# A two-block forward pass on one core: a gather in split fp32r, half of the Fourier columns, modulation in smaller steps, and norms regrouped

## The chip, the cores and the metric

One Trainium2 chip, one core of it. The time is device microseconds (us) of one execution of the whole program, inputs and outputs in HBM. Engines by the profile's names: PE (TensorE matmul), PEld (its weight load), DVE (VectorE), ACT (ScalarE), POOL (GpSimd), SP (SyncE, which here only issues DMAs).

## The reference, cut to what matters

Two blocks follow each other on 256 tokens of 1024 values, everything in fp32.

```python
def first_block(x, mem, ...):
    x = x + parallel_mixer(rms_norm(x, g_mix), w_in, ...)          # mLSTM in two directions, gMLP
    x = x + memory_cross_attention(rms_norm(x, g_xattn), rms_norm(mem, g_mem), w_q, w_kv, w_o)
    x = x + hier_moe(rms_norm(x, g_moe), ...)                      # 32 experts, two per token
    return rms_norm(x, g_final)

def _layer(x, xc, c, c_ctx, ...):                                  # second block: two of these
    shift, scale, gate = split(silu(c) @ w_mod + b_mod, 3)         # the modulation; also from c_ctx
    h = rms_norm(x, norm_g) * (1 + scale) + shift                  # hc likewise from the context xc
    # h @ w_in is cut into attention, Fourier, convolution and pooling branches
    y = real(fft2(u_f over tokens and over 64 channels)) @ w_fourier
    return x + gate * (concat(branches) @ w_out), xc + ...         # the context only in the first layer
```

In the experts' part each token's row is copied to two places of a list that is sorted by expert, each expert takes its rows through silu(x Wg) * (x Wu) times Wd, and the weighted results are added up.

## The kernel before, in words

Activations stand with channels on the partitions: X[:, 0] is the stream, X[:, 1] the context, H their normed forms, 8 tiles of 128 channels by 256 tokens. Weights come in 2 MB pieces into a ring of five slots (ring) and, for the context's work, in 1 MB pieces into two halves (cw); SP issues every load in a fixed order as soon as a matmul group that used the slot last is done (load, line 530; context_loads_up_to, line 568). The program is written engine by engine. ORDER (line 53) lists all groups of matmuls in the order in which PE runs them, with the engine that empties each PSUM bank ("a" ACT, "v" DVE); from it come the bank of each group and all waits (full, emptied, lines 453 and 459).

- Start: x is turned (turn_tokens, line 646), vec1 too, squared and summed (ss1, norm_sum, line 656: DVE adds the eight tiles of squares to two, PE sums them over the partitions with a matrix of ones), then the memory is turned, then come qk0 and qk1, the first half MBs of the first weight.
- A norm is a chain over three engines: DVE squares and adds (squares, line 1792), PE sums, ACT takes the root (root, line 1423), DVE takes the reciprocal and multiplies eight tiles (norm, line 1800; modulated_norm, line 1821), and PE's next projection waits for the tiles one by one (tile_ready, line 664).
- The modulation of the second block (line 766) is work that depends on little else. Each of 2 x 6 chunks is one group mr of eight matmuls and, one chunk later, one group mt of four turnings. It is laid where PE would wait: 3 + 1 chunks around the mixer's end, one behind ss3, one in the softmax, one behind ss4, three behind the router's turned tokens (hk), two ahead of the gather (lines 846 to 1083).
- The router runs on DVE from lg (line 2029) to P_ready (line 2097). The gather (line 1087) is a matmul of the tokens hk with a matrix Pm of zeros and ones, 8 groups xs of 2 matmuls.
- Expert loop (line 1137): per expert gate and up (16 matmuls in two column halves), turnings, down (8 matmuls), turnings. In the holes of that loop PE does one step after another of the first layer's context branch (context, line 896; a step is mostly four matmuls). plan_context (line 90) deals the steps of CX_UNITS to the 65 holes; EARLY_STEPS of them are done ahead of the loop.
- Between the blocks (lines 1190 to 1256): results are turned and added up (co), ss5 and the norm with g_final, then 0ss and the modulated norm of layer 0, with the context's last output group cxw3 (four steps) between. Then two layers (line 1225). A Fourier branch is four matmuls with 256 cosines and 256 sines (group B), four with the channel transform (yf), and w_fourier (wf), which DVE multiplies with the gate (line 2350). Layer 1 begins with 1ss and then cxk1, four context steps.
- POOL issues small loads at the start (line 614) and computes nothing.

Of the kernel before, what the change touches and what calls it, by code (L numbers as in the profile page):

```python
# [41 lines left out]
DFT0, CD0, POOL0, ROPE0 = 0, 1024, 1280, 1280 + 2048  # L42
# [8 lines left out]
NORMS = ["ss1", "ss2", "ss3", "ss4", "ss5", "0ss", "1ss"]  # L51
SQ_BASE = {name: n for n, name in enumerate(NORMS)}
# [4 lines left out]
ORDER += [(f"mem{g}", "a") for g in range(4)] + [("qk0", "a"), ("qk1", "a"), ("ss2", "a")]  # L57
# [8 lines left out]
def modulation_groups(L, c0, c1):  # L66

    names = []
    for c in range(c0, c1):
        names += [f"mr{L}{c}"] + ([f"mt{L}{c - 1}"] if c else [])  # L70
    return names + ([f"mt{L}5"] if c1 == 6 else [])
# [6 lines left out]
ORDER += [(n, "a") for n in modulation_groups(0, 0, 3)]  # L78
ORDER += [(f"yT{g}", "v") for g in range(4)] + [(n, "a") for n in modulation_groups(0, 3, 4)]
ORDER += [(f"wo{g}", "v") for g in range(4)] + [("ss3", "a")] + [(n, "a") for n in modulation_groups(0, 4, 5)]  # L80
ORDER += [(f"xq{g}", "a") for g in range(4)] + [(f"S{g}", "a") for g in range(4)]
ORDER += [(n, "a") for n in modulation_groups(0, 5, 6)]
ORDER += [(f"pT{h}", "a") for h in range(4)] + [(f"xo{h}", "a") for h in range(4)]
ORDER += [(f"xw{g}", "v") for g in range(4)] + [("ss4", "a")] + [(n, "a") for n in modulation_groups(1, 0, 1)]
ORDER += [("lg", "v")] + [(f"hk{g}", "a") for g in range(4)] + [(n, "a") for n in modulation_groups(1, 1, 4)]
ORDER += [("pos", "v"), ("start", "v"), ("cxq", "ca")] + [(n, "a") for n in modulation_groups(1, 4, 6)]
# [13 lines left out]
EARLY_STEPS = 7  # L100
# [47 lines left out]
for L in range(2):  # L148
    ORDER += [("cxw3", "cv"), ("0ss", "a"), ("c1ss", "a")] if L == 0 else [("1ss", "a"), ("cxk1", "a")]
    ORDER += [(f"{L}qkv0", "a"), (f"{L}qkv1", "a"), (f"{L}za", "a"), (f"{L}uf", "a"), (f"{L}zc", "a")]  # L150
# [4 lines left out]
    ORDER += [(f"{L}B0", "a"), (f"{L}B1", "a"), (f"{L}dT", "a")] + [(f"{L}xP{g}", "a") for g in range(4)]  # L155
# [7 lines left out]
def place_in_banks():  # L163
# [3 lines left out]
    for n, (name, who) in enumerate(ORDER):  # L167
        if who in ("ca", "cv"):
            b, cx = 5 + cx % 3, cx + 1
        else:  # L170
# [16 lines left out]
def first_and_second_block(nc, t):  # L187
# [19 lines left out]
    before += mod_chunks(0, 4, 5)  # L207
    before += [(f"wq{i}", [(0, rows(t["w_q_x"][0], 512 * i, 512))], f"xq{2 * i + 1}") for i in range(2)]
    before += mod_chunks(0, 5, 6)
    before += [(f"wox{i}", [(0, rows(t["w_o_x"][0], 512 * i, 512))], f"xw{2 * i + 1}") for i in range(2)]  # L210
    before += mod_chunks(1, 0, 6)
# [44 lines left out]
    with ExitStack() as ctx:  # L256
# [10 lines left out]
        AR = 14368  # L267
        ar = sb("ar", [P, AR])
# [85 lines left out]
        Pw = view(3072, 1024, t=2, a=512)  # L354
        xs = view(4096, 8 * AP_, k=8, a=AP_)
# [27 lines left out]
        B2 = mrow  # L383
        yf2 = view(13824, 512, k=2, s=256)
        dT2 = view(3072, 512, k=2, s=256)
        sqx = view(8704, 2048, k=8, s=256)

# [9 lines left out]
        cxB = mr.rearrange("p (i n) -> p i n", i=2)  # L397
        cxyf = mr[:, 0:512].rearrange("p (k s) -> p k s", k=2)
        cxdT = mr[:, 512:1024].rearrange("p (k s) -> p k s", k=2)
        cxtp = mr[:, 0:512].rearrange("p (k s) -> p k s", k=2)  # L400
# [7 lines left out]
        mod_read = sem("mod_read")  # L408
        cx_conv, c1_sq, c1_ready = sem("cx_conv"), sem("c1_sq"), sem("c1_ready")
# [7 lines left out]
        csq_ready = sem("csq_ready")  # L417
        ld_first = sem("ld_first")
# [201 lines left out]


        @block.tensor
        def _(pe):
# [32 lines left out]
            def norm_sum(name, sq):  # L656

                b = group(name)
                pe.wait_ge(sq_ready, SQ_BASE[name] + 1)
# [106 lines left out]
            def modulation(L, c0, c1):  # L766
# [19 lines left out]
                if c1 == 6:  # L786
                    turned(5)
# [1640 lines left out]
```

## Time and profile before

| | |
|---|---|
| median of 3 runs | 1201.42 us (1199.23 to 1203.49) |
| profiled execution | 1202.06 us, its span 1200.3 us |
| mean granted clock of PE | 0.979 of full speed |
| busy: PE, PEld, DVE, ACT, POOL | 1127.3, 709.0, 326.2, 207.2, 18.4 us |
| moved by DMA | 321.79 MB, mean 268 GB/s |

The span runs from the first to the last instruction. An fp32 matmul shows as two records. Matmuls are pipelined and their ends are modelled, so records overlap a little, and a time per record is best taken from a long row, its length by its count. Where all matmuls come from one helper they have one line (634; turnings 637), and a place is found by its time and its tiles.

### The profile page before, as it was taken

How to read it: one execution, taken by the hardware profiler on the slowest of the kernel's cores; microseconds unless marked ns; L12 is line 12 of the kernel's file. 1: busy time of each engine (PE TensorE's matmuls, PEld its weight loads, DVE VectorE, ACT ScalarE, POOL GpSimd, SP SyncE). 2: the span in 40 equal slices, each digit the busy share in tenths (PEclk: the TensorE clock that was granted, in tenths of full speed). 3: DMA queues.
4: the chain of work that ended last, by engine and by line, in shares of the span. 5: the costliest groups of instructions: out<-in, count | busy, mean ns of one | idle time of the engine just before them, and what ended most of it. 6: DMA issues, size and time to landing. Idle time of an engine off the chain costs nothing.

```text
span 1200.3 us, 12550 instructions
## 1 busy us (share of the span) xinstructions
PE 1127.3 (94%) x5235; PEld 709.0 (59%) x5235; DVE 326.2 (27%) x717; ACT 207.2 (17%) x399; POOL 18.4 (2%) x38
## 2 busy tenths in 40 slices
PE   5999999999899999998999989999887999999998
PEld 4855756788754444443444444434455687868777
DVE  5530246322342110121111101121127514233231
ACT  2112232003032210122111111101120113101230
POOL 3200000000000000000000000000000000000000
PEclk9999999999999999999999989999998999999999
DMA  9965436843574999999999999999981254323300
GB/s 303 225 221 172 172 131 216 290 157 123 210 310 193 422 420 419 419 423 428 420 428 419 427 411 427 420 419 418 418 302 50 84 195 141 105 70 139 140 1 35
DMA packets 84731, 321.79 MB, mean 268 GB/s; under 512 B 6510, under 2 KB 28082, under 8 KB 72002
## 3 DMA queue, kind: packets, MB, share of 16 engines
q1 hardware_dynamic: 83136, 318.73, 67.8%
q0 software_dynamic: 1232, 1.46, 1.0%
q8 instruction: 44, 0.72, 0.2%
q10 hardware_dynamic: 306, 0.77, 0.2%
q14 instruction: 13, 0.11, 0.0%
HBM read 319.90 MB, written 1.05 MB: 267 GB/s over the span
## 4 chain that ended last, share of the span: by engine, by line
PE 90%; DVE 3%; DMA 3%; issue 2%; ACT 1%; SPq 0%; ACTq 0%; DVEq 0%
PE bank L634 84%; PE bank L637 6%; DMA ar<-in_mem_dram 2%; DMA cw<-in_w_in_dram 2%; DVE ar L1774 1%; DVE X L1782 0%; DVE H L1774 0%; DVE rs L1802 0%; DVE ar L1782 0%; DVE X L1774 0%; ACT ar L1525 0%; DVE sm L2013 0%; ACT ar L1418 0%; DVE rs L2264 0%; ACT sd L1418 0%
## 5 line engine op out<-in xcount | busy, mean ns | idle before, releaser
L634 PE MATMUL bank<-ring,ar 128*64 128x512 f32 (+1 forms) x1584 | 358.1, 599 | 24.7 <-issue 24.5
L634 PEld LDWEIGHTS bank<-ring,ar 128*64 128x64 f32 x1584 | 122.8, 139 | 242.1 <-issue 238.5
L1418 ACT ACTIVATE ar<-bank 128x512 f32<-128x512 f32 x165 | 97.1, 610 | 637.5 <-PE bank L634 583.7
L634 PE MATMUL bank<-H,ring 128*128 128x256 f32 x832 | 183.1, 380 | 0.0
L634 PEld LDWEIGHTS bank<-H,ring 128*128 128x128 f32 x832 | 157.7, 190 | 26.9 <-ACT ar L1418 3.0
L634 PE MATMUL bank<-ring,H 128*128 128x512 f32 (+1 forms) x384 | 142.4, 530 | 1.4 <-DVE H L1778 1.4
L634 PE MATMUL bank<-ar,ring 128*128 128x256 f32 x528 | 115.3, 379 | 0.0
L634 PEld LDWEIGHTS bank<-ring,H 128*128 128x128 f32 x384 | 73.7, 193 | 66.5 <-issue 61.4
L2111 DVE COPY ar<-bank 128x512 f32 x32 | 22.1, 692 | 334.0 <-PE bank L637 334.0
L634 PEld LDWEIGHTS bank<-ar,ring 128*128 128x128 f32 x528 | 99.8, 190 | 14.1 <-issue 0.8
L634 PE MATMUL bank<-H,cw 128*128 128x256 f32 x352 | 84.8, 386 | 4.9 <-DMA cw<-in_w_in_dram 4.9
L637 PEld LDWEIGHTS bank<-c,ar 128*128 128x128 f32 x483 | 57.9, 147 | 48.6 <-issue 39.6
L637 PE MATMUL bank<-c,ar 128*128 128x128 f32 x483 | 71.8, 288 | 15.7 <-DMA ar<-in_x_dram 8.8
L634 PEld LDWEIGHTS bank<-H,cw 128*128 128x128 f32 x352 | 64.8, 193 | 13.3 <-DMA cw<-in_w_in_dram 5.1
L634 PE MATMUL bank<-ar 128*128 128x256 f32 (+3 forms) x240 | 52.1, 388 | 1.6 <-ACT ar L1418 1.6
L1774 DVE TENSOR_TENSOR ar<-ar,bank 128x256 f32<-128x256 f32 (+1 forms) x40 | 19.0, 475 | 102.1 <-ACT ar L1654 69.4
L634 PEld LDWEIGHTS bank<-ar 128*128 128x128 f32 (+1 forms) x240 | 37.9, 183 | 13.7 <-issue 7.2
L634 PE MATMUL bank<-cw,H 128*128 128x256 f32 x160 | 37.1, 381 | 0.0
L634 PEld LDWEIGHTS bank<-cw,H 128*128 128x128 f32 x160 | 29.5, 190 | 4.9 <-issue 1.3
L2316 DVE TENSOR_REDUCE sm<-bank 128x1 f32<-128x512 f32 x16 | 11.0, 685 | 64.5 <-PE bank L634 64.5
L1418 ACT ACTIVATE sd<-bank,sm 128x256 f32<-128x256 f32 x9 | 4.3, 473 | 130.7 <-PE bank L634 130.7
L2106 DVE COPY ar<-ar 128x512 f32 x32 | 13.7, 428 | 45.6 <-ACT ar L1418 21.3
(227 smaller groups left out, 585.6 us busy)
## 6 DMA issues: line engine op xcount, KB each, us to landing
ring<-in_w_gate_dram SPq DMA_DIRECT2D x32, 2048.0 KB, 16.9
ring<-in_w_up_dram SPq DMA_DIRECT2D x32, 2048.0 KB, 15.5
ring<-in_w_down_dram SPq DMA_DIRECT2D x32, 2048.0 KB, 12.4
ring<-in_w_in_dram SPq DMA_DIRECT2D x15, 2048.0 KB, 12.0
ring<-in_w_mod_dram SPq DMA_DIRECT2D x12, 2048.0 KB, 7.9
ring<-in_w_out_dram SPq DMA_DIRECT2D x6, 2048.0 KB, 8.0
cw<-in_w_in_dram SPq DMA_DIRECT2D x12, 1024.0 KB, 14.1
ring<-in_w_kv_x_dram SPq DMA_DIRECT2D x4, 2048.0 KB, 8.9
```

The lines of the kernel that those rows point to most:

```text
L634: last[0] = pe.matmul(o, lhsT, rhs, start=start, stop=stop)
L637: last[0] = pe.transpose(o, a, ident[0:a.shape[0], 0:a.shape[0]])
L1418: act.activation(dst, src, func, **kw).then_inc(drains[ORDER[INDEX[name]][1]], 1)
L1774: return dve.tensor_tensor(o, a, b, op)
L2106: dve.tensor_copy(xe[:, e % 2], xs[:, :, bass.ds(starts[e], C)]).then_inc(x_ready, 1)
L2111: taken(dve.tensor_copy(o, b[:, :].rearrange("p (j h c) -> p h j c", j=4, h=2)))
L2316: link(dve.tensor_reduce(m, b[:, :], AX.X, ALU.max))
```

## The change

- Gather: POOL parts hk into a high part in fp32r (hkh) and the rest (hkl), once ACT has emptied it; PE runs four fp32r matmuls per group instead of two in fp32.
- Fourier: only cosines 0 to 128 and sines 1 to 127 are multiplied (256 columns in all), one group B instead of two, yf in two parts without adding; DVE makes the sums and differences that the mirrored columns need (mirrored).
- Modulation: the same 24 groups, dealt one by one instead of in chunks: 5, 2, then 1 ahead of ss3 and 2 behind, 3 in the softmax, 1 ahead of ss4 and 3 behind, 4 behind hk, 3 ahead of the gather. The loads of chunks 0.5 and 1.0 move one place forward.
- Memory: turned behind qk0. ss1 is summed by PE over all eight tiles.
- Norms between the blocks: one sum, weighted with g_final^2 + eps, gives the first layer's norm directly from the sum of both blocks (gain0); the stream itself is normed with g_final behind it, from a sum of its own (s1s; squares by ACT, adds by POOL). cxw3's four steps: two ahead of ss5, two behind. c1ss behind the projection qkv. Of cxk1's steps two go ahead of 1ss. EARLY_STEPS goes from 7 to 5.

```diff
-DFT0, CD0, POOL0, ROPE0 = 0, 1024, 1280, 1280 + 2048
+DFT0, CD0, POOL0, ROPE0 = 0, 512, 768, 768 + 2048
+HALF = S // 2 + 1
...
-ORDER += [(f"mem{g}", "a") for g in range(4)] + [("qk0", "a"), ("qk1", "a"), ("ss2", "a")]
+ORDER += [("qk0", "a")] + [(f"mem{g}", "a") for g in range(4)] + [("qk1", "a"), ("ss2", "a")]
...
+ORDER += next_modulation(5) + [(f"yT{g}", "v") for g in range(4)] + next_modulation(2)
+ORDER += [(f"wo{g}", "v") for g in range(4)] + next_modulation(1) + [("ss3", "a")] + next_modulation(2)
...
+ORDER += [(f"xw{g}", "v") for g in range(4)] + next_modulation(1) + [("ss4", "a")] + next_modulation(3)
+ORDER += [("lg", "v")] + [(f"hk{g}", "a") for g in range(4)] + next_modulation(4)
+ORDER += [("pos", "v"), ("start", "v"), ("cxq", "ca")] + next_modulation(3)
...
-EARLY_STEPS = 7
+EARLY_STEPS = 5
...
@@ POOL
+            for tt in range(TT):
+                emptied(gp, f"hk{2 * tt + 1}")
+                for c in range(2):
+                    n = slice(c * 512, c * 512 + 512)
+                    gp.tensor_copy(hkh[:, tt, n], hk[:, tt, n]).then_inc(hk_high, 1)
+                    gp.wait_ge(hk_high, 2 * tt + c + 1)
+                    gp.tensor_tensor(hkl[:, tt, n], hk[:, tt, n], hkh[:, tt, n], ALU.subtract).then_inc(hk_low, 1)
+            for g in range(1, 4):
+                gp.wait_ge(s1_square, g + 1)
...
+                gp.tensor_tensor(sq1[:, 0:2], sq1[:, 0:2], sq1[:, 2 * g:2 * g + 2], ALU.add).then_inc(s1_part, 1)
@@ PE
+                if name == "ss1":
+                    for k in range(KT):
+                        if k % 2 == 0:
+                            pe.wait_ge(sq_ready, k // 2 + 1)
+                        mm(b[:, 0:S], ones, sq[:, k], k == 0, k == KT - 1)
...
+            modulation_fill(1)
             norm_sum("ss3", H[:, 0])
-            modulation(0, 4, 5)
+            modulation_fill(2)
...
+            modulation_fill(1)
             norm_sum("ss4", H[:, 0])
-            modulation(1, 0, 1)
+            modulation_fill(3)
...
-            modulation(1, 1, 4)
+            modulation_fill(4)
...
-            context_fill(4)
-            modulation(1, 4, 6)
+            context_fill(2)
+            modulation_fill(3)
...
+            pe.wait_ge(hk_low, 4)
...
-                    mm(b[:, :], hk[:, tt, k * P:k * P + P], Pm[:, tt, :], tt == 0, tt == 1)
+                    mm(b[:, :], hkh[:, tt, k * P:k * P + P], Pmr[:, tt, :], tt == 0, False)
+                    mm(b[:, :], hkl[:, tt, k * P:k * P + P], Pmr[:, tt, :], False, tt == 1)
...
+            context_fill(2)
             norm_sum("ss5", sqx)
...
-                    context_fill(4)
-                    norm_sum("0ss", sqx)
-                    b = group("c1ss")
-                    pe.wait_ge(c1_sq, 1)
+                    context_fill(2)
+                    pe.wait_ge(s1_part, 3)
+                    b = group("s1s")
                     for k in range(2):
-                        mm(b[:, 0:S], ones, H[:, 1, k], k == 0, k == 1)
+                        mm(b[:, 0:S], ones, sq1[:, k], k == 0, k == 1)
                     filled()
                 else:
+                    context_fill(2)
                     norm_sum("1ss", H[:, 0])
-                    context_fill(4)
+                    context_fill(2)
...
+                b = group(f"{L}B")
                 for i in range(2):
-                    b = group(f"{L}B{i}")
                     for tt in range(TT):
-                        mm(b[:, :], uf[:, tt, i * P:i * P + P], dft[:, tt, :], tt == 0, tt == 1)
+                        mm(b[:, i * S:i * S + S], uf[:, tt, i * P:i * P + P], dft[:, tt, :], tt == 0, tt == 1)
...
-                    mm(b[:, i * S:i * S + S], cc[:, CD0:CD0 + P], B2[:, i, 0:S], True, False)
-                    mm(b[:, i * S:i * S + S], cc[:, CD0 + P:CD0 + 2 * P], B2[:, i, S:2 * S], False, True)
+                    mm(b[:, i * S:i * S + HALF], cc[:, CD0:CD0 + P], B2[:, i, 0:HALF])
+                    mm(b[:, i * S + HALF:i * S + S], cc[:, CD0 + P:CD0 + 2 * P], B2[:, i, HALF:S])
@@ ACT
-            root("ss5")
+            for g in range(4):
+                emptied(act, f"co{g}")
+                act.activation(flat(sq1[:, 2 * g:2 * g + 2]), flat(X[:, 0, 2 * g:2 * g + 2]), ACT.Square)\
+                    .then_inc(s1_square, 1)
+            root("ss5", sm[:, 1144:1145])
+            take("s1s", sd[:, 1], lambda b: b[:, 0:S], ACT.Sqrt, scale=1.0 / D, bias=eps[:, 0:1])
@@ DVE
+            def mirrored(o, b, room):
+                even = b[:, :].rearrange("p (k s) -> p k s", k=2)[:, :, 0:HALF]
+                odd = b[:, :].rearrange("p (k s) -> p k s", k=2)[:, :, HALF:S]
+                up_, down_ = room[:, :, 0:HALF - 2], room[:, :, HALF:S]
+                link(dve.tensor_copy(down_, odd))
+                tt_(up_, even[:, :, 1:HALF - 1], down_, ALU.add)
+                link(tt_(down_, even[:, :, 1:HALF - 1], down_, ALU.subtract))
+                tt_(o[:, :, 1:HALF - 1], o[:, :, 1:HALF - 1], up_, ALU.mult)
+                tt_(o[:, :, S - 1:HALF - 1:-1], o[:, :, S - 1:HALF - 1:-1], down_, ALU.mult)
+                return tt_(o[:, :, 0:HALF:HALF - 1], o[:, :, 0:HALF:HALF - 1], even[:, :, 0:HALF:HALF - 1], ALU.mult)
...
-            residual("co", sqx)
-            norm("ss5", X[:, 0], X[:, 0], lambda k: v1(V_GFIN, k))
             for g in range(4):
-                squares(X[:, 0], sqx, g)
-            context_residual(3)
+                b = full(dve, f"co{g}")
+                v = X[:, 0, 2 * g:2 * g + 2].rearrange("p k s -> p (k s)")
+                taken(tt_(v, v, b[:, :], ALU.add))
+                for k in (2 * g, 2 * g + 1):
+                    ins = stt(sqx[:, k], X[:, 0, k], weight[:, k:k + 1], X[:, 0, k], ALU.mult, ALU.mult)
...
-                modulated_norm(L, 0, h_ready)
+                modulated_norm(L, 0, h_ready, None if L else gain0)
+                if L == 0:
+                    emptied(dve, "s1s")
+                    link(dve.reciprocal(rs[:, 1], sd[:, 1]))
+                    for k in range(KT):
+                        ins = stt(X[:, 0, k], X[:, 0, k], v1(V_GFIN, k), rs[:, 1], ALU.mult, ALU.mult)
+                    link(ins)
+                    context_residual(3)
...
-                taken(tt_(pair(oT[:, 0:2]), pair(oT[:, 0:2]), b[:, :], ALU.mult))
+                taken(mirrored(oT[:, 0:2], b, yf2))
```

## Rows read from the trace of the kernel before

**Rows 1.** The page's first part: busy us, share of the span, instructions.
```profile
PE 1127.3 (94%) x5235; PEld 709.0 (59%) x5235; DVE 326.2 (27%) x717; ACT 207.2 (17%) x399; POOL 18.4 (2%) x38
```

**Rows 2.** Windows: busy us of each engine (count), granted clock, DMA share, GB/s.
```profile
323.10:329.80 6.70, 6.67 (x33) 6.45 (x33) 2.65 (x7) 0.00 (x0) 0.00 (x0) 0.60 0.95 347
680.00:720.00 40.00, 34.63 (x164) 17.41 (x162) 4.46 (x8) 3.96 (x8) 0.00 (x0) 0.92 1.02 417
```

**Rows 3.** Timeline of SP's DMA issues, behind expert 0's gate and up.
```profile
380.29 0.33 SPq L539 DMA_DIRECT2D ring<-in_w_down_dram  x1
```

**Rows 4.** Timeline of PE: start, us, operation, count [idle before <-releaser]; ss4 to expert 0.
```profile
319.00 1.10 PE L634 MATMUL bank<-H,c 128*128 128x256 f32 x4 [2.39 <-DVE H L1774]
320.04 1.92 PE L634 MATMUL bank<-ring,sc 128*32 128x512 f32 x16
323.13 6.83 PE L634 MATMUL bank<-wr,H 128*128 128x36 f32 x32 [1.17 <-DVE H L1782]
...
357.53 13.90 PE L634 MATMUL bank<-ar 128*128 128x512 f32 x32
...
373.17 7.09 PE L634 MATMUL bank<-ring,ar 128*64 128x512 f32 x32
```

**Rows 5.** Timeline of PE at the start: ss1, qk0 with qk1, ss2.
```profile
15.90 2.07 PE L634 MATMUL bank<-H,c 128*128 128x256 f32 x4 [3.25 <-DVE H L1774]
...
23.46 14.26 PE L634 MATMUL bank<-H,ring 128*128 128x256 f32 x64
37.56 1.03 PE L634 MATMUL bank<-ar,c 128*128 128x256 f32 x4
```

**Rows 6.** Timeline of PE: ss3, modulation, xq.
```profile
234.15 1.10 PE L634 MATMUL bank<-H,c 128*128 128x256 f32 x4 [2.39 <-DVE H L1774]
235.18 3.24 PE L634 MATMUL bank<-ring,sc 128*32 128x512 f32 x16
...
239.17 27.79 PE L634 MATMUL bank<-H,ring 128*128 128x256 f32 x128
```

**Rows 7.** Timeline of PE in layer 0: B with pooling, yf, turned weights.
```profile
1011.34 5.58 PE L634 MATMUL bank<-ring,ar 128*128 128x512 f32 x24
...
1018.66 1.89 PE L634 MATMUL bank<-mrow,ring 128*128 128x256 f32 x8
...
1021.25 1.91 PE L637 MATMUL bank<-c,ar 128*128 128x128 f32 x16
```

**Rows 8.** Timeline of DVE: the norm behind ss4, the router's first and last operations.
```profile
322.50 3.26 DVE L1782 SCALAR_TENSOR_TENSOR H<-X,vT,rs 128x256 f32<-128x256 f32 x8
330.07 0.23 DVE L1774 TENSOR_TENSOR sm<-bank,rb 128x72 f32<-128x72 f32 x1 [4.31 <-PE bank L634]
...
344.97 0.19 DVE L2078 COPY sm<-bank 128x32 f32<-128x32 f32 x1 [1.51 <-PE bank L634]
...
349.51 0.75 DVE L1782 SCALAR_TENSOR_TENSOR ar<-c,sm,ar 128x512 f32<-128x512 f32 x1
350.43 0.48 DVE L2097 MEMSET ar<- 128x512 f32 x1 [0.17 <-DVE ar L1782]
```

**Rows 9.** Timeline of the start: a memset of one column on POOL and on DVE.
```profile
0.25 0.10 POOL L2416 MEMSET const-float32-0.0<- 128x1 f32 x1 [0.25 <-issue]
...
2.86 0.06 DVE L1786 MEMSET sm<- 128x1 f32 x1
```

**Rows 10.** Timeline of PE between the blocks: ss5 and layer 0's projection.
```profile
909.94 1.10 PE L634 MATMUL bank<-ar,c 128*128 128x256 f32 x4 [2.40 <-DVE ar L1774]
...
927.65 16.11 PE L634 MATMUL bank<-ring,H 128*128 128x512 f32 x32 [1.44 <-DVE H L1778]
```

**Rows 11.** Timeline of PE: 1ss and layer 1's projection.
```profile
1058.90 1.10 PE L634 MATMUL bank<-H,c 128*128 128x256 f32 x4 [2.58 <-DVE H L1774]
...
1066.74 13.90 PE L634 MATMUL bank<-ring,H 128*128 128x512 f32 x32
```

**Rows 12.** Timeline of DVE: the first finished tile behind 1ss.
```profile
1063.19 0.35 DVE L1778 TENSOR_SCALAR H<-H,mod 128x256 f32<-128x256 f32 x1
```

More of the change, by code:

```diff
@@ L48 @@
 V_NG, V_BMOD, V_C, V_CW2, V_CB2, V_PS, NV2 = 0, 16, 64, 80, 92, 96, 100
-NORMS = ["ss1", "ss2", "ss3", "ss4", "ss5", "0ss", "1ss"]
-SQ_BASE = {name: n for n, name in enumerate(NORMS)}
+NORMS = ["ss1", "ss2", "ss3", "ss4", "ss5", "1ss"]
+SQ_BASE = {name: 3 + n if n else 0 for n, name in enumerate(NORMS)}
 H_BASE = {name: 8 * n for n, name in enumerate(NORMS)}
 ORDER = [(f"x{g}", "a") for g in range(4)] + [("vec1", "v"), ("ss1", "a")]
-ORDER += [(f"mem{g}", "a") for g in range(4)] + [("qk0", "a"), ("qk1", "a"), ("ss2", "a")]
+ORDER += [("qk0", "a")] + [(f"mem{g}", "a") for g in range(4)] + [("qk1", "a"), ("ss2", "a")]
 ORDER += [(f"ctx{g}", "a") for g in range(4)] + [("vec2", "v"), ("qk2", "a"), ("qk3", "a"), ("css", "a")]
@@ L63, with next_modulation @@
 ORDER += [(f"A{j}", "v") for j in range(4)] + [("vm2", "a"), ("vm3", "a")]
[L66 to L71, printed above, removed]
+MODULATION = ["mr00"]
+for c in range(1, 6):
+    MODULATION += [f"mr0{c}", f"mt0{c - 1}"]
+MODULATION += ["mt05", "mr10"]
+for c in range(1, 6):
+    MODULATION += [f"mr1{c}", f"mt1{c - 1}"]
+MODULATION += ["mt15"]
+dealt = [0]
+def next_modulation(n):
+    dealt[0] += n
+    return [(name, "a") for name in MODULATION[dealt[0] - n:dealt[0]]]
 ORDER += [(f"KT{d}", "v") for d in range(2)] + [(f"QK{t}", "v") for t in range(2)]
@@ L169, in place_in_banks @@
             b, cx = 5 + cx % 3, cx + 1
+            if name == "cxw3":
+                b = next(c for c in (b, 5, 6, 7) if c not in (bank["ss5"], at % 8))
         else:
@@ L267, in first_and_second_block @@
         AR = 14368
+        with nc.sbuf_tensor("arR", [P, AR], F32R) as arR:
+            pass
         ar = sb("ar", [P, AR])
@@ L1029, in context @@
                 emptied(pe, "cxpl")
-                for i in range(4):
+                for i in range(3):
                     yield from to_channels_(f"cxw{i}", half_weights(pe, f"cx_w{i}"), cxT)
+                w = half_weights(pe, "cx_w3")
+                b = group("cxw3")
+                for low in (0, 4):
+                    for m in range(2):
+                        for k in range(low, low + 4):
+                            mm(b[:, m * S:m * S + S], w[:, k, m * P:m * P + P], cxT[:, k],
+                               (m, k) == (0, 0), (m, k) == (1, KT - 1))
+                        if (low, m) == (4, 1):
+                            filled("cxw3")
+                        yield
                 pe.wait_ge(c1_ready, 1)
@@ L1261, in _ @@
                         if tt == 0:
-                            tile_ready(f"{L}ss", k)
+                            tile_ready("1ss" if L else "ss5", k)
                         mm(b[:, :], H[:, 0, k, tt * P:tt * P + P], w[:, k, :], k == 0, k == KT - 1)
+                    filled()
+                if L == 0:
+                    pe.wait_ge(c1_sq, 1)
+                    b = group("c1ss")
+                    for k in range(2):
+                        mm(b[:, 0:S], ones, H[:, 1, k], k == 0, k == 1)
                     filled()
@@ L1631, in context @@
                 take_turned(1)
-                for i in range(2):
-                    yield due(f"cxB{i}")
-                    take(f"cxB{i}", cxB[:, i])
+                yield due("cxB")
+                take("cxB", flat(cxB))
                 yield due("cxup")
@@ L1695, in _ @@
                     take_heads(f"{L}qkv{tt}", qkv[:, tt, 0:256], 0, 1)
+                if L == 0:
+                    take("c1ss", sd[:, 1], lambda b: b[:, 0:S], ACT.Sqrt, scale=1.0 / D, bias=eps[:, 0:1])
                 if L == 1:
@@ L1726, in _ @@
                     exps(n_)
-                for i in range(2):
-                    take(f"{L}B{i}", B2[:, i])
+                take(f"{L}B", flat(B2))
                 take(f"{L}dT", flat(dT2))
```

187 lines of the change are left out of this document (106 added, 81 removed), and 2 rows, old and new, of the table CX_UNITS.

## The prediction

> **What bounds the kernel now.** I read the page first, then the windows, then the timeline of each place that the change touches. PE is busy 94% of the span [rows 1], so time is won where PE works less, where it waits, or where its clock is down. But the stages have different limits. In the expert loop the windows show PE at 34.63 of 40 us while the DMA engines are full, at 417 GB/s [rows 2]: that loop ends when its bytes have come, and a matmul taken out of it, or put into it, is worth nothing. Its steady stream starts when expert 0 has read its gate and up weights: the next load is issued at 380.29 us [rows 3], as the 7.09 us of matmuls that begin at 373.17 us are over [rows 4]. So whatever brings expert 0 forward moves the whole loop and all behind it. Before the loop and after it PE is the bound, and there the reader should look for idle PE ahead of each norm (about 2.4 us, while DVE adds and squares) and for the half clock that can follow: of the levels 1.2 and 2.4 GHz a mean of 0.60 of the upper one was granted from 323.1 to 329.8 us, behind the idle stretches ahead of 319.00 and 323.13 us [rows 2, 4].
>
> **The change part by part.** All in times of the profiled execution.
>
> *Memory behind the first projection, first norm summed raw.* Now the sum ss1 runs at 15.90 us on four slow records, the memory is turned, qk0 and qk1 run from 23.46 us, and ss2 comes at 37.56 us [rows 5]. After, ss1 has 16 records (no adds on DVE, so it can start 3 us sooner, right behind the turning of x), qk0 follows, then memory. Sixteen records cost 3.5 us at the 0.22 us of qk0's and 8.3 us at the 0.52 us of the present sum: the sum ends between 16.2 and 21 us, against 17.97 us now. The memory, turned later, costs 1.9 us if the clock is up, half of what it costs with the clock down. The ends are a gain of 2.6 us and a loss of 1.5 us; I take a gain of 0.7 us, near the middle. The memory's evictions move behind qk0's on ACT and its squares on DVE move with them; both are idle there, and qk1 (7 us) covers them up to ss2.
>
> *Half chunks around ss3.* The matmuls of chunk 4 move from behind ss3 into the 2.39 us gap ahead of it; behind it come as many groups as now. The gap costs idle time and then clock: the 16 records at 235.18 us take 3.24 us [rows 6], where the same take 1.92 us at 320.04 us [rows 4]. DVE still sets ss3, at 234.15 us; from a sum to the first matmul on its norm it takes 4.13 us (319.00 to 323.13 us [rows 4]), so xq starts at 238.3 us, not at 239.17 us: 0.9 us. In the softmax stage the three groups are as long as now: nothing, 0.7 us either way in the range.
>
> *Half chunks around ss4, and the routing.* ss4 stays at 319.00 us, since DVE sets it; one matmul group fits into the gap. Its eviction now stands on ACT ahead of the table for the root, which I charge 0.4 us, so the router's matmul lg starts at 323.5 us. Its 32 records took 6.83 us with the clock down [rows 4]. At the 0.12 us of a 128-column record [rows 7] the first half goes at the pace of the norm's eight tiles, 0.41 us each [rows 8], and lg ends at 328.7 us, not 329.8. The 16 turnings behind it take 1.9 us (to 330.6). Then four groups (two of 1.9 us, two turnings of 0.5 us) and 1.0 us of waiting, since the last turning needs an eviction that stands behind the router's second exponential on ACT: 336.4 us. Positions, one context step, starts: 339.6 us. Two context steps (3.5 us; two more went into the expert loop, where DMA hides them) and the last three groups, 3.1 us: 346.2 us. DVE's own chain takes 5.9 us from the copy of the starts (344.97 us) to the end of the last memset (350.91 us) [rows 8], so it is done at 345.6 us. The gather starts at 346.2 us, not at 357.53 us.
>
> *The split on POOL.* Eight operations on 128x512, behind the evictions of hk, are new; no row shows POOL compute on such a tile. Below: DVE's times, 0.48 us for a pass and 0.75 us with two operands [rows 8], 4.9 us in all. Above: POOL's memset of one column takes 0.10 us where DVE's takes 0.06 us [rows 9], so 1.7 times, 8.2 us. They start about 330.3 us, so even the longer ends at 338.5 us: covered, with 8 us to spare. But the same stretch holds DVE's routing, from 330.07 us on [rows 8], and no row shows the two engines reading SBUF at once. The delay lies between 0 and POOL's whole 8.2 us. I take 2.0 us, nearer to 0, since the reductions and the copies from PSUM in that chain have at most one operand in SBUF.
>
> *The gather.* Sixteen fp32 matmuls of 512 columns are 32 records and 13.90 us [rows 4], 0.87 us for each matmul, or 4.1 cycles of 2.4 GHz per column. The change issues 32 matmuls in another format, which no row shows. Ends: four cycles again (27.8 us, a loss of 13.9 us) and one (0.217 us each, 6.95 us). I take one: four is what a product of two values in two parts each needs, and the change hands over values that are already parted. The page "FP8 and Floating Point Precision" of the Trainium skill (TensorE Precision Notes) has true FP32 as four passes and names a reduced-precision read of a 4-byte value; the first agrees with the 4.1 cycles, the second no run here shows, and by it the gather would also take 6.95 us.
>
> Together: the gather runs from 346.2 + 2.0 = 348.2 us to 355.2 us, and expert 0 starts 1.75 us later, as now (15.64 us from start to start, 13.90 of it gather [rows 4]): 356.95 us instead of 373.17 us, **16.2 us**.
>
> *Expert loop.* A Fourier load is 0.26 MB smaller: 0.6 us at 417 GB/s. The halved context matmuls there are worth nothing.
>
> *One weighted sum between the blocks.* Now ss5 starts at 909.94 us behind a 2.40 us gap, a second norm follows, and the projection starts at 927.65 us and takes 16.11 us, its clock partly down [rows 10]. After, two context steps cover the gap and ss5 runs from 911.1 us. From the start of such a sum to the first finished tile it is 4.64 us (1058.90 to 1063.54 us [rows 11, 12]): 915.8 us. PE meanwhile does two more steps (to 915.5) and the new sum s1s (to 916.4); the squares for it run on ACT beside the matmuls of co, its three adds on POOL. The projection starts at 916.4 us, takes 13.90 us as at 1066.74 us [rows 11], and then c1ss takes 0.9 us. That is 11.25 + 2.2 - 0.9, **12.5 us**. New on DVE are a reciprocal, eight products and the last context residual behind the modulated norm, done about 928.3 us, ahead of c1ss at 930.3 us; what they are later than that, PE waits.
>
> *Second layer.* The 2.58 us gap ahead of its sum is filled by two of the four context steps behind it [rows 11]; the sum then starts at 1059.8 us, the tile is there 4.64 us later, at 1064.4 us instead of the projection's 1066.74 us: 2.3 us.
>
> *Half Fourier columns.* Per layer four matmuls at 1011.34 us go from 512 to 256 columns, 8 records from 0.43 to 0.22 us, 1.7 us; the eight records at 1018.66 us go from 256 to 129 or 127 columns, 0.22 to 0.12 us [rows 7], 0.8 us. Two layers: 5.0 us. One product on DVE becomes six operations (about 2.4 us instead of 0.7 us), covered by the attention values on PE (3.5 us) and the first tiles of the output.
>
> Sum: 0.7 + 0.9 + 16.2 + 0.6 + 12.5 + 2.3 + 5.0 = 38.2 us. The profiled execution took 1202.06 us (its span 1200.3), which gives 1163.9 us; the median of the runs shown is 0.64 us below it: **1163 us**.
>
> **The rivals.** *A: POOL and DVE shut each other out* at 330 to 345 us, and PE's clock falls in the wait. Price 8.2 us instead of 2.0, and 2 us for the clock: 1171 us. Against it: the one-operand half of that chain. The page "SBUF — State Buffer" of the Trainium skill (Who interferes with whom) says that a DVE operation with two SBUF inputs and a GpSimd operation that reads SBUF exclude each other for a whole instruction; this rival is what it would do, and no run here shows it.
>
> *B: the other format gains nothing*, at two cycles per column: 13.9 us for the gather, 1170 us; with four cycles 1184 us.
>
> *C: the expert loop doesn't follow*, because its first loads, or those of the modulation ahead of them, come too late. The 17.8 us before the loop are lost: 1181 us. Against it: the load behind the full ring is issued only when expert 0 has read its weights [rows 3].
>
> *D, slower: POOL's split becomes the wait ahead of the gather.* With t us per operation it ends at 330.3 + 8 t. The gather was put at 348.2 us; beyond 386.4 us all 38.2 us are eaten, so it decides from t = 7.0 us. At 8 us: 394.3 us, 46.1 us late, 1209 us. Against it: ten times DVE's time.
>
> *E, better:* no price on POOL, clock up from the first sum: 1159 us.
>
> **How the numbers follow.** Forecast 0.48, A 0.22, B 0.09, C 0.08, D 0.03, E 0.10. The low end, 1153, is E with 5 us for clock that I don't count; the high end, 1179, takes in A and B together. A measurement of this kernel can tell 0.3%, 3.6 us, from no change; all cases but D lie far below that, and 0.02 is left for mishaps that add up to no change: faster 0.95, same 0.02, slower 0.03.
>
> **What would show it.** Right: 32 gather records of about 0.22 us in 7 us; no PE gap over 1 us ahead of ss3, ss4, ss5 and 1ss; lg's records at 0.12 us; expert 0 near 356 us; layer 0's projection about 11 us closer behind co. Wrong: gather records of 0.43 us or more (B); DVE's routing stretched beside POOL's operations (A); PE idle ahead of the gather with POOL still busy (D); expert 0 early but not the loop's end (C).

## The result, and the profile after

After the change the kernel takes 1188.76 us (median of 4 runs, 1186.82 to 1191.72), against 1202.45 us for the kernel before in the same comparison: ratio 0.9902, 95% interval 0.9878 to 0.9926. It is faster by 1%, by 13.7 us and not by the 38 us forecast, and lies 9.8 us above the range's high end. The profiled execution took 1187.02 us (span 1184.8). What is missing is seen at two places, and a little at a third.

**Ahead of the gather.** Timeline of PE in the kernel after the change (columns as in [rows 4]: start, us, operation, count, [idle before <-releaser]); matmuls are now line 666, turnings 669.

```profile
317.21 1.10 PE L666 MATMUL bank<-H,c 128*128 128x256 f32 x4 [0.54 <-DVE H L1846]
...
321.66 5.80 PE L666 MATMUL bank<-wr,H 128*128 128x36 f32 x32 [0.47 <-DVE H L1854]
...
339.22 1.12 PE L669 MATMUL bank<-c,mrow 128*128 128x128 f32 x4 [3.35 <-ACT mrow L1481]
340.13 2.18 PE L666 MATMUL bank<-sm,c 128*128 128x32 f32 x10
...
353.19 7.54 PE L666 MATMUL bank<-arR 128*128 128x512 f32 x32
...
362.48 7.09 PE L666 MATMUL bank<-ring,ar 128*64 128x512 f32 x32
```

Against [rows 4] the 2.39 us gap ahead of ss4 is down to 0.54 us, lg starts 1.5 us sooner, and the gather's 32 records take 7.54 us instead of 13.90. But there is a new wait of 3.35 us at 339.22 us, put down to ACT, and the gather starts at 353.19 us where 348.2 us was forecast (346.6 us with the 0.7 and 0.9 us that were to be won ahead of ss4). Expert 0 starts at 362.48 us: 10.7 us sooner than before, where 0.7 + 0.9 + 16.2 = 17.8 us was forecast. ACT was not the cause: its eviction stands behind an exponential that waits for DVE's choice of experts. Timelines of DVE and then POOL, same kernel:

```profile
331.13 1.30 DVE L1851 TENSOR_SCALAR sm<-sm 128x64 f32<-128x64 f32 x1
...
333.04 0.22 DVE L2117 TENSOR_REDUCE sm<-sm 128x2 f32<-128x64 f32 x1
333.30 1.06 DVE L1846 TENSOR_TENSOR sm<-c,sm 128x64 f32<-128x64 f32 x1
```
```profile
330.40 0.61 POOL L643 CAST arR<-ar 128x512 fp32r<-128x512 f32 x1 [275.41 <-ACT ar L1609]
331.10 1.27 POOL L645 TENSOR_TENSOR arR<-ar,arR 128x512 fp32r<-128x512 f32 x1
332.32 0.60 POOL L643 CAST arR<-ar 128x512 fp32r<-128x512 f32 x1
333.00 1.27 POOL L645 TENSOR_TENSOR arR<-ar,arR 128x512 fp32r<-128x512 f32 x1
```

The reader lays one over the other: the DVE operation that starts at 331.13 us ends at 332.43 us, right after POOL's, which began at 331.10 us; the one at 333.30 us ends at 334.36 us, as POOL's second subtraction does (334.27 us). The TENSOR_REDUCE between them takes its usual 0.22 us. PE's wait then costs clock, as the last of these windows shows (columns as in [rows 2]; the first is the stretch of the turnings behind lg, where the clock was down once already). The ten records at 340.13 us take 2.18 us; in the kernel before they took 1.20 us.

```profile
327.50:331.00 3.50, 3.50 (x20) 3.17 (x23) 2.98 (x14) 2.60 (x3) 0.60 (x1) 0.50 1.02 435
...
336.00:339.20 3.20, 0.00 (x0) 0.00 (x0) 2.89 (x10) 0.72 (x4) 2.09 (x3) 0.98 0.99 425
339.20:346.00 6.80, 6.78 (x26) 5.77 (x26) 0.93 (x5) 0.74 (x3) 0.00 (x0) 0.51 0.83 354
```

**Between the blocks.** Timelines of PE and of DVE, kernel after the change:

```profile
878.30 5.46 PE L669 MATMUL bank<-c,ar 128*128 128x128 f32 x33 [2.47 <-DVE X L1854]
884.87 0.93 PE L669 MATMUL bank<-c,ar 128*128 128x128 f32 x7 [1.12 <-issue]
...
904.27 1.10 PE L666 MATMUL bank<-ar,c 128*128 128x256 f32 x4
905.21 3.62 PE L666 MATMUL bank<-H,cw 128*128 128x256 f32 x16
908.66 1.03 PE L666 MATMUL bank<-ar,c 128*128 128x256 f32 x4
919.08 15.78 PE L666 MATMUL bank<-ring,H 128*128 128x512 f32 x32 [9.40 <-issue]
```
```profile
908.56 0.35 DVE L1850 TENSOR_SCALAR H<-H,mod 128x256 f32<-128x256 f32 x1
...
913.04 1.74 DVE L2366 RECIPROCAL rs<-sd 128x256 f32<-128x256 f32 x1
914.82 3.26 DVE L1854 SCALAR_TENSOR_TENSOR X<-X,vT,rs 128x256 f32<-128x256 f32 x8
918.11 0.88 DVE L1854 SCALAR_TENSOR_TENSOR X<-bank,mod,X 128x256 f32<-128x256 f32 x2
```

The gaps ahead of ss5 and of the second norm [rows 10] are gone, as meant, and the first finished tile of H is there at 908.91 us. But PE then sits idle for 9.40 us. "issue" means that the trace names no releaser. The time names it: the projection starts at 919.08 us, and the last row of DVE, which reads a bank, ends at 918.99 us. It is the context residual of cxw3. The plan of banks gives cxw3 bank 7, and the next user of bank 7 is 0qkv0, layer 0's first projection. Before the change the next user was c1ss.

POOL holds up DVE here too: beside POOL's three adds for s1s, each about 1.3 us, three of DVE's adds on 128x512 take 1.64 us instead of 0.69 us. PE doesn't wait for it: the last of the three ends at 904.12 us, and PE is busy with the two context steps till 904.19 us.

**A third, smaller one** stands in the first two of these PE rows: the 40 turnings behind the expert loop are broken by 1.12 us of "issue". In the kernel before they are one row:

```profile
888.05 4.56 PE L637 MATMUL bank<-c,ar 128*128 128x128 f32 x40 [2.39 <-DVE X L1782]
```

**What came as forecast.** Timelines of PE, kernel after the change: layer 0's Fourier branch, layer 1's norm.

```profile
1003.30 3.87 PE L666 MATMUL bank<-ring,ar 128*128 128x256 f32 x24
...
1008.91 1.06 PE L666 MATMUL bank<-mrow,ring 128*128 128x129 f32 x8
...
1049.03 1.03 PE L666 MATMUL bank<-H,c 128*128 128x256 f32 x4
1049.89 3.62 PE L666 MATMUL bank<-cw,H 128*128 128x256 f32 x16
1053.74 13.97 PE L666 MATMUL bank<-ring,H 128*128 128x512 f32 x32 [0.23 <-DVE H L1850]
```

Against [rows 7] 5.58 and 1.89 us have become 3.87 and 1.06 us, 2.54 us per layer; against [rows 11] the 2.58 us gap ahead of 1ss is gone.

### The profile page after: what moved, and what is told of

It is laid out like the page before. It is cut to its first block, busy times and chain, and to the rows that moved or that the text cites. A ratio compares the mean times of both kernels' runs of the same rounds, so it can differ in the third digit from the quotient of the medians.

```text
span 1184.8 us, 12600 instructions
## 1 busy us (share of the span) xinstructions
PE 1114.2 (94%) x5247; PEld 709.7 (60%) x5247; DVE 332.1 (28%) x730; ACT 207.1 (17%) x399; POOL 29.8 (3%) x49
## 4 chain that ended last, share of the span: by engine, by line
PE 90%; issue 4%; DVE 3%; DMA 2%; ACT 1%; ACTq 0%; DVEq 0%
PE bank L666 85%; PE bank L669 6%; DMA cw<-in_w_in_dram 1%; DMA ar<-in_x_dram 1%; DVE sm L1846 1%; DVE rs L1875 0%; DVE ar L1846 0%; DVE ar L1854 0%; ACT ar L1481 0%; DVE H L1854 0%; DVE sm L1851 0%; ACT sd L1481 0%; ACT mrow L1481 0%; DVE X L1854 0%; DVE rs L2362 0%
## 5 line engine op out<-in xcount | busy, mean ns | idle before, releaser
L1481 ACT ACTIVATE ar<-bank 128x512 f32<-128x512 f32 x161 | 93.5, 598 | 641.6 <-PE bank L666 593.7
L1846 DVE TENSOR_TENSOR ar<-ar,bank 128x256 f32<-128x256 f32 (+2 forms) x40 | 17.9, 448 | 84.4 <-ACT ar L1721 59.7
L666 PE MATMUL bank<-ar 128*128 128x256 f32 (+2 forms) x208 | 38.2, 356 | 1.6 <-ACT ar L1481 1.6
L666 PEld LDWEIGHTS bank<-ar 128*128 128x128 f32 (+1 forms) x208 | 31.9, 182 | 6.5 <-ACT ar L1481 2.2
L1481 ACT ACTIVATE mrow<-bank 128x512 f32<-128x512 f32 x17 | 10.0, 593 | 88.9 <-PE bank L666 88.8
L1846 DVE TENSOR_TENSOR X<-X,bank 128x512 f32<-128x512 f32 x12 | 8.3, 688 | 59.8 <-PE bank L666 59.8
## 6 DMA issues: line engine op xcount, KB each, us to landing
ring<-in_w_up_dram SPq DMA_DIRECT2D x32, 2048.0 KB, 16.4
ring<-in_w_down_dram SPq DMA_DIRECT2D x32, 2048.0 KB, 12.5
```

The costliest lines, as they stand in the source:

```text
L666: last[0] = pe.matmul(o, lhsT, rhs, start=start, stop=stop)
L1481: act.activation(dst, src, func, **kw).then_inc(drains[ORDER[INDEX[name]][1]], 1)
L1846: return dve.tensor_tensor(o, a, b, op)
```

## Experiments

Times are medians; ratios are to the kernel before, run on the same chip, with 95% intervals. The medians of before were 1200.61 us (e1 to e4), 1201.22 us (e5 to e8) and 1200.83 us (e9 to e11).

**e1_bank: another bank for cxw3.**

```diff
-                b = next(c for c in (b, 5, 6, 7) if c not in (bank["ss5"], at % 8))
+                b = bank["co0"]
```

> The last context projection (cxw3) gets the PSUM bank of co0 instead of the bank that layer 0's projection needs next. Theory (the projection waits 9.4 us for the context residual, which stands behind the modulated norm and eight products on DVE, to empty that bank): layer 0's first projection starts right behind s1s, near 910 us instead of 919.08 us, takes 13.9 to 14.5 us instead of 15.78 us, and the whole gets 10 to 12 us shorter: about 1177.5 us. Rival (the projection waits for its weights or for its first norm tile, and the bank is only the last of several): the start moves by less than 2 us and the time stays at 1187 to 1189 us.

1177.92 us, ratio 0.9803 (0.9771 to 0.9835). Timeline of PE:

```profile
907.14 1.10 PE L666 MATMUL bank<-ar,c 128*128 128x256 f32 x4
...
911.53 1.03 PE L666 MATMUL bank<-ar,c 128*128 128x256 f32 x4
912.39 13.90 PE L666 MATMUL bank<-ring,H 128*128 128x512 f32 x32
```

The projection follows s1s without idle time and takes 13.90 us: one line of the bank plan held 10.8 us. The weights and the norm's tiles were there all along; the rival falls.

**e2_hold: POOL's split waits for the choice of experts.**

```diff
+            gp.wait_ge(A_ready, 1)
             for tt in range(TT):
                 emptied(gp, f"hk{2 * tt + 1}")
```

> POOL's split waits until DVE has chosen the experts (A_ready); nothing else is changed. Theory (POOL's eight operations stretch DVE's small operations of the choice): the chain from the copy of lg to A_ready takes about 6.3 us as before the change instead of 11.1 us, the positions come about 4 to 5 us sooner, the split runs beside the positions and the starts and ends near 342 to 344 us, and the gather starts at 347 to 350 us instead of 353.19 us: 1183 to 1186 us. Rival 1 (the stretch comes from elsewhere, such as ACT or the clock): chain unchanged, 1188 to 1190 us. Rival 2 (the stretch only moves to the operations behind the choice, which build the selection matrix): the chain is short, but the gather starts no sooner, 1187 to 1190 us.

1181.31 us, ratio 0.9831 (0.9796 to 0.9866), a little better than expected. In its profile (span 1186.0, the longest of its five runs) all work up to lg ran 2.5 us later than in the profile above, so distances tell more than times: from lg to the gather 25.95 us (324.17 to 350.12 us), against 31.53 us after the change. That is 5.6 us; the medians fell by 7.4 us, and the rest is less than the runs of e2 differ among themselves.

**e3_fp32: no split, the gather in fp32 again.**

```diff
-                    gp.tensor_copy(hkh[:, tt, n], hk[:, tt, n]).then_inc(hk_high, 1)
...
-                    mm(b[:, :], hkh[:, tt, k * P:k * P + P], Pmr[:, tt, :], tt == 0, False)
-                    mm(b[:, :], hkl[:, tt, k * P:k * P + P], Pmr[:, tt, :], False, tt == 1)
+                    mm(b[:, :], hk[:, tt, k * P:k * P + P], Pm[:, tt, :], tt == 0, tt == 1)
```

> No split on POOL; the gather is 16 fp32 matmuls again, as before the change, everything else as after it. Theory (the split costs 5 to 7 us through DVE's choice and PE's clock, so that nearly all of what the shorter gather gives is given back): gather 13.9 us instead of 7.5 us, but it starts 5 to 7 us sooner, and the whole comes to 1187 to 1190 us, the same as after the change within 2 us. Rival (the split costs little, the choice is slow for another reason): gather starts at the same 353 us, the whole is 6.4 us longer, 1195 us.

1188.03 us, ratio 0.9886 (0.9854 to 0.9919): the same as after the change. As the change was made, the split gave back all that the shorter gather won. Timeline of DVE in e3, the same two operations and a reduction:

```profile
330.66 0.20 DVE L1842 TENSOR_SCALAR sm<-sm 128x64 f32<-128x64 f32 x1
...
331.15 0.22 DVE L2108 TENSOR_REDUCE sm<-sm 128x2 f32<-128x64 f32 x1
331.40 0.22 DVE L1837 TENSOR_TENSOR sm<-c,sm 128x64 f32<-128x64 f32 x1
```

Without POOL they take 0.20 and 0.22 us instead of 1.30 and 1.06 us, and the reduction is unchanged. From the copy of lg to A_ready DVE needs 6.3 us (327.52 to 333.86 us) instead of 11.1 us (327.57 to 338.70 us).

**e4_both: e1 and e2 together.**

> The bank of e1 and the held split of e2 together. Theory: the two waits are far apart (at 330 to 350 us and at 910 to 920 us) with the DMA-bound loop between them, which follows its first expert; the gains add up to 14 to 17 us: 1172 to 1175 us. Rival (the loop does not follow an earlier start by so much): no more than e1 gives alone, 1177 us.

1169.34 us, ratio 0.9728 (0.9694 to 0.9762), somewhat below what was expected; 19.4 us less than after the change, and 10.8 + 7.4 = 18.2 us is the sum of the single gains. Timelines of PE and POOL:

```profile
346.69 7.55 PE L667 MATMUL bank<-arR 128*128 128x512 f32 x32 [0.27 <-DVE ar L2174]
...
355.98 7.09 PE L667 MATMUL bank<-ring,ar 128*64 128x512 f32 x32
```
```profile
333.77 0.61 POOL L644 CAST arR<-ar 128x512 fp32r<-128x512 f32 x1 [277.37 <-DVE sm L1847]
```

Expert 0 starts at 355.98 us; the forecast was 373.17 - 17.8 = 355.4 us. That they are so close is in part luck: in e2, e6 and e8, with the same routing, expert 0 starts at 359.3 to 359.4 us, because there ss3 and all behind it already run some 3 us later (ss3 at 236.56 us in e2, at 233.57 us in e4). The distance tells more: from lg to expert 0 it was 50.04 us before, 33.45 us was forecast, and e4 takes 34.79 us. The split now runs beside DVE's work on the starts and the selection matrix, from 333.77 to 341.45 us, and still stretches some of it (from the copy of the starts to the last memset 7.0 us instead of 5.9 us in e3), but the gather waits only 0.27 us for that.

**e5_nojump: PE's unused code path left out.** PE's part of the path for overfull experts, which this input doesn't enter, is missing; all else as e4.

```diff
-            with pe.If(rows_max > C):
...
-                pe.wait_ge(slow[YS], NE * 4)
```

> On the kernel with both waits taken away, PE's code path for experts with more rows than fit (it follows the expert loop, and this input never enters it) is left out, so that PE runs straight on from the loop into the turnings. Every version after the change shows PE idle for 0.3 to 2.5 us inside the 40 turnings between the loop and co, released by nothing that the trace names, and the kernel before shows none. Theory (PE waits there for its own instructions behind the jump over the left-out path): the gap is gone, the 40 turnings take 4.6 us in one piece, co has the full clock, and the whole takes 2 to 4 us less than with both waits away, 1165 to 1167 us. Rival (the gap is a bank or an eviction that comes late): the gap stays, 1169 us.

1166.70 us, ratio 0.9711 (0.9683 to 0.9739).

**e6_pad, e10_pad192, e11_pad128: e4 with PE's code moved.** e6 has 64 waits at the start of PE's program; e10 and e11 have 192 and 128 of them inside the path that is never entered:

```diff
             with pe.If(rows_max > C):
+                for _ in range(192):
+                    pe.wait_ge(v_chain, 1)
```

> On the kernel with both waits taken away, 64 waits that are long fulfilled are put at the start of PE's program, where PE has no data yet: all of PE's code behind moves by 64 instructions. Theory (the gap inside the 40 turnings comes from where the code lies): the gap changes its place among the 40 turnings or its length by more than 1 us; the whole within 3 us of 1169 us. Rival (the gap is a wait for data): the same gap at the same turning.

> On the kernel with both waits taken away, 192 waits are put into the code path of PE that this input never enters, so nothing more is executed, and all of PE's code behind the jump moves by 192 instructions. In all versions with the gap PE goes on 7 to 9 us after the end of the last expert's turnings, while the place of the gap went from behind the 33rd to behind the 17th turning with 64 instructions. Theory (PE has the code up to some block's end and waits for the next block, which comes some 8 us after the jump): with 192 instructions, if a block is 256, the gap falls some 16 matmuls later than with none, into co, where 8 us are over: 40 turnings in one piece, no gap over 0.5 us, whole as without the jump, 1166 to 1167 us. Rival (any move of the code is as likely to be worse): a gap stays, 1169 to 1175 us.

> The same with 128 instructions. Theory: the gap falls behind the first one or two of the 40 turnings, and PE goes on 8 us after the jump with nearly all of them still to do: idle 6 to 8 us, the whole 6 to 8 us longer than without the jump, 1172 to 1176 us. Rival (the gap has no fixed time): the same 1169 us as without the padding.

1174.70 us (ratio 0.9790, 0.9755 to 0.9825), 1165.99 us (0.9707, 0.9683 to 0.9732) and 1174.60 us (0.9789, 0.9757 to 0.9820). Timelines of PE behind the loop: e5, e6, e10, e11.

```profile
872.40 4.58 PE L670 MATMUL bank<-c,ar 128*128 128x128 f32 x40 [0.96 <-DVE ar L2147]
877.94 14.05 PE L667 MATMUL bank<-ar 128*128 128x256 f32 x64 [0.96 <-DVE ar L2303]
```
```profile
873.44 2.05 PE L672 MATMUL bank<-c,ar 128*128 128x128 f32 x17 [2.15 <-DVE X L1857]
879.69 4.34 PE L672 MATMUL bank<-c,ar 128*128 128x128 f32 x23 [4.20 <-issue]
```
```profile
873.29 6.22 PE L670 MATMUL bank<-c,ar 128*128 128x128 f32 x40 [2.21 <-DVE X L1857]
880.40 14.05 PE L667 MATMUL bank<-ar 128*128 128x256 f32 x64 [0.89 <-ACT ar L1484]
```
```profile
873.20 0.30 PE L670 MATMUL bank<-c,ar 128*128 128x128 f32 x1 [1.87 <-DVE X L1857]
879.83 6.24 PE L670 MATMUL bank<-c,ar 128*128 128x128 f32 x39 [6.33 <-issue]
```

Without the path there is no gap. e6 came out longer than expected, a miss (the gap behind the 17th turning is longer, too), e10 and e11 as the theory had it. In e10 the 40 turnings are in one piece but take 6.22 us, at a granted clock of 0.62 to 0.66 till 878 us; e5's take 4.58 us at 1.00. With the path the gap stands behind the 33rd turning (no padding), the 17th (64) or the first (128), its length 2.52, 4.20 and 6.33 us; with 192 there is none. So each 64 instructions move it by 16 turnings. What stays nearly the same is the moment at which PE goes on: 7.1 to 9.0 us after the end of the last expert's turnings in the nine profiles with a gap (8.18 in e4, 8.40 in e6, 8.50 in e11). The trace shows no fetch of code, but the theory that fits is that PE has code up to some point and waits for the rest, which comes about 8 us after the jump; where that point lies among the matmuls decides whether the wait is seen. Nothing but the place of PE's code differs among e4, e10 and e11. In time e10 and e11 are clearly apart (8.6 us by the medians); the intervals of e4, e5 and e10 overlap, so that what the gap costs e4 is not resolved.

**e7_deal: e4 with the modulation dealt as before the change.**

```diff
-            modulation_fill(1)
-            norm_sum("ss4", H[:, 0])
-            modulation_fill(3)
+            norm_sum("ss4", H[:, 0])
+            modulation_fill(1)
...
-            modulation_fill(4)
+            modulation_fill(6)
```

> On the kernel with both waits taken away, the modulation groups are dealt out as before the change: none ahead of ss3, of ss4 none ahead and one behind it, six behind the turnings of hk and five behind the starts; the loads in the order of before. Theory (the groups moved into the gaps ahead of the norms cost nothing there, and each costs its time where it stood): lg starts near 323.1 us instead of 321.2 us, two groups more stand between the turnings and the positions and two more behind the starts, 2.6 us each, and the gather starts 5 to 7 us later; the whole 1174 to 1177 us. Rival (only the gaps count, DVE's chains set the gather's start either way): 2 us later, 1171 us.

1175.41 us, ratio 0.9790 (0.9761 to 0.9820): the new dealing is worth 6.1 us, in the middle of what was expected; the rival's 2 us is too little. Timeline of PE:

```profile
320.83 1.10 PE L667 MATMUL bank<-H,c 128*128 128x256 f32 x4 [2.39 <-DVE H L1844]
321.86 1.92 PE L667 MATMUL bank<-ring,sc 128*32 128x512 f32 x16
324.96 6.83 PE L667 MATMUL bank<-wr,H 128*128 128x36 f32 x32 [1.17 <-DVE H L1852]
```

The two gaps ahead of ss4 and lg are back, as in [rows 4].

**e8_shift: e4 with the banks behind the loop moved on by two.**

```diff
+        if n == LAST_OF_EXPERTS:
+            at += 2
```

> On the kernel with both waits taken away, the banks of everything behind the expert loop move on by two, so that the first four turnings behind the loop use banks that no context projection holds. Theory: PE no longer waits for the context residual there (1.9 us, released by DVE's X), only for the copy of the last expert's result: the wait falls to about 1.0 us and the whole by 1 to 2 us, which the comparison can hardly tell from nothing (1167 to 1169 us). Rival (the turnings are held by ACT's or DVE's evictions anyway): co starts no sooner, 1169 us.

1170.12 us, ratio 0.9740 (0.9702 to 0.9777): no gain, a miss. PE waits 1.89 us there as before, now put down to DVE's copy, which was over 0.98 us earlier (875.73 against 876.71 us). In e5 the same turnings start 0.06 us after that copy, and 0.8 us before the residual ends (872.40 against 873.26 us). So PE never waited there for the context residual that the trace names; its end and PE's start merely fall together. The jump costs some 0.9 us or more at that place, too: PE starts 0.96 to 1.57 us behind the copy in ten profiles with the path.

**e9_fourier: the kernel before with the half Fourier columns alone.** The Fourier part of the diff, on the kernel before; cxw3 keeps bank 7 of its plan.

> The kernel before with the half Fourier columns alone (and the last context projection kept in its bank). Theory (PE is the bound in both layers, and the mirrored products on DVE are hidden): per layer the matmuls on the DFT columns and the turning of dT behind them take 3.9 instead of 5.6 us and the complex product 1.1 instead of 1.9 us, no new wait on PE, and the whole is 5 us shorter, ratio about 0.996. Rival (the six operations on DVE that take the place of one come late for the output): ratio 0.998 to 1.000.

1194.98 us, ratio 0.9968 (0.9945 to 0.9990): 3.8 us by the ratio, 5.9 us by the medians, on both sides of the expected 5. The interval ends below 1, so something was gained; but it overlaps the rival's 0.998 to 1.000, and by its time alone the rival doesn't fall. The trace speaks against it: the output's 128 records begin at 1020.40 us, and PE is not idle ahead of them. Timeline of PE:

```profile
1005.86 3.87 PE L636 MATMUL bank<-ring,ar 128*128 128x256 f32 x24
...
1011.47 1.05 PE L636 MATMUL bank<-mrow,ring 128*128 128x129 f32 x8
```

## Why the prediction missed, point by point

Two of the prediction's own tests were "layer 0's projection about 11 us closer behind co" and "expert 0 near 356 us". Neither held after the change. The first holds in e1 (22.84 us from co to the projection instead of 34.15, 11.3 us closer), the second in e4 (355.98 us, with the luck named there).

- **One weighted sum, 12.5 us: the step that failed.** The prediction listed the last context residual behind the modulated norm, a reciprocal and eight products, put its end at 928.3 us and named c1ss, at 930.3 us, as what waits for it. It didn't ask who else waits. The residual empties cxw3's bank, and the projection opens that bank. From co's start to the matmuls behind projection and c1ss it was 50.10 us before (893.50 to 943.60 us), 48.88 us after (886.68 to 935.56 us) and 37.44 us in e1 (889.55 to 926.99 us): 1.2 us gained instead of 12.5, and 12.7 us with another bank. The sizes of PE's steps were right (from ss5 to the projection 5.25 us in e1, 5.3 us forecast), the list of waiters was not, and no rival held this wait.
- **The split on POOL, "I take 2.0 us": mis-sized, and rival A happened.** POOL's eight operations take 7.8 us (330.40 to 338.17 us), within the bounds of 4.9 and 8.2 us. DVE's choice grew by 4.8 us and PE lost clock in the wait, 0.51 granted from 339.2 to 346.0 us. By the medians of e2 it cost 7.4 us; rival A had priced it at 8 us above the forecast. Rival D didn't come: POOL was done 15 us ahead of the gather. The reason given against it was half true: reductions were not touched, but operations with two operands and the TENSOR_SCALAR with one were held for the rest of POOL's operation. On the Trainium skill's page "SBUF — State Buffer" (Who interferes with whom) the two engines share a port pair that one instruction holds to its end, tensor_reduce aside, tensor_scalar included where it runs in a two-port mode; the 0.22, 1.06 and 1.30 us agree with it; that tensor_scalar ran in such a mode here is not shown.
- **The gather, 6.95 us:** 7.54 us. Rival B falls. The price of four passes for plain fp32 stands as in [rows 4] (13.90 us in e3 too).
- **Gaps ahead of ss3 and ss4:** xq starts at 238.16 us (forecast 238.3). From xq to ss4 it is 79.05 us instead of 79.83 us (239.17 to 319.00 us), 0.8 us in a stage that the prediction put at nothing; that makes up for the start's 0.7 us, by luck. From ss4 to lg it is 4.45 us where 4.5 us was forecast (4.13 us before): the charge for the eviction showed. But lg's records take 0.18 us, not 0.12, and the 16 turnings behind it 3.65 us, not 1.9, at a granted clock of 0.50: the gaps are filled and the clock falls all the same. The 1.0 us of waiting behind them didn't come in e4, and so from lg to the positions it is 14.6 us there (321.19 to 335.81 us) where the forecast had 12.9 us, 1.7 us too little.
- **Start, 0.7 us: nothing.** ss1 starts at 12.56 us, 3.3 us sooner, and ss2 at 37.67 us (37.56 in [rows 5]; 36.30 to 37.22 us in e1 to e8, e10 and e11, but 35.34 us in e9, which has the old start). The 3 us are lost behind it, in a wait for the first norm's tiles and in qk0 at a lower clock (8.83 us for 32 records, 7.07 us for qk1's 32). The prediction doesn't name that wait; before the change the memory's turnings lay in it. Timeline of PE, kernel after the change:

```profile
12.56 4.75 PE L666 MATMUL bank<-H,c 128*128 128x256 f32 x16
20.34 8.83 PE L666 MATMUL bank<-H,ring 128*128 128x256 f32 x32 [3.03 <-DVE H L1854]
...
30.76 7.07 PE L666 MATMUL bank<-H,ring 128*128 128x256 f32 x32
37.67 1.03 PE L666 MATMUL bank<-ar,c 128*128 128x256 f32 x4
```

- **Second layer, 2.3 us, and Fourier, 5.0 us:** 2.4 us (end of the output to the projection: 1056.32 to 1066.74 us by [rows 11], now 1045.73 to 1053.74 us) and 2 x 2.54 us.
- **Expert loop, 0.6 us:** not seen. From expert 0's first matmul to the last expert's turnings it is 511.9 us before (373.17 to 885.07 us) and 511.3 to 517.8 us in eleven profiles after (the change, e1 to e8, e10, e11; the longest in e4's profile, the slowest of its seven runs). It follows an earlier start, so rival C falls, but on average 2 us less than fully; why is open.
- **Not in the prediction at all:** the wait for code behind the loop, 2.6 us by e5 and 3.4 us by e10, both medians against e4's and neither clear of noise. It is where the program grew and shrank elsewhere that decides it; no row of before hints at it.

From the forecast's 1163 us to 1188.76 us it is 25.8 us. e4 takes 19.4 us of that away (10.8 for the bank alone, 7.4 for POOL alone), and e10 another 3.4 us, which is not clear of noise. That leaves 1165.99 us, 3 us above the forecast: the start's 0.7 us, some 1.3 us from lg to expert 0 and the loop's 2 us are among them, and the softmax stage's 0.8 us stands against them. e10 beats both kernels: 2.9% below the one before.

## What to carry to other kernels

Where work moves behind other work on an engine, list everything that it releases, PSUM banks above all, and look up the next user of each in the plan: one bank cost here nearly all that the regrouping won (11.4 of 12.7 us between the blocks). Work on an idle engine is not free: POOL's held up DVE here at both places where the two computed side by side. Put it where DVE's operations are not waited for, and look at both timelines side by side. A gap that the trace puts down to "issue", or to an operation that merely ended at that moment, is a question: compare it in two versions that differ in one thing.

## What the runs showed of the hardware

- Beside POOL's CAST (0.6 us) or TENSOR_TENSOR (1.27 us) on 128x512 in SBUF, DVE's TENSOR_TENSOR and TENSOR_SCALAR on 64 columns in SBUF that start later wait till POOL's ends: up to 1.30 us instead of 0.20. TENSOR_REDUCE doesn't. Where both began at 336.82 us, DVE's took its usual 0.22 us and POOL's subtraction 1.35 us.
- Two fp32r matmuls do an fp32 matmul's work in 54% of its time when the operand comes parted: 7.54 against 13.90 us.
- Code behind a jump over a path that isn't taken can arrive late, about 8 us after the jump here, as e5, e6, e10 and e11 suggest. The page has two queues of the kind "instruction". This is the larger one (queue, kind: packets, MB, share of 16 DMA engines), 0.72 MB in 44 packets; in e5, where only PE's code is shorter than in e4, it has 42:

```profile
q8 instruction: 44, 0.72, 0.2%
```

  The Trainium skill's page "Runtime: NRT & Kernel Launch" (Instruction fetch mechanics) has code come in blocks of 16 KiB, 256 instructions, and a taken branch out of the blocks at hand wait for a fetch; 16.4 KB a packet, and a gap that 64 and 128 instructions move and 192 take away, agree.
